# Expert products with the tokens stationary: 512 weight columns streamed, every product split in three

## What was changed

All three expert products now hold the tokens stationary and stream 512 weight columns as three split products. The weights come from HBM in chunks of 128 partitions x 2048 columns (8 KB in a row; the host lays them out so), 12 chunks per block. ACT splits a chunk in one operation (`high`), DVE in one (`low`), and PE runs 12 matmuls on it (`chunk`): eight with the high part, four with the low part. The ring has 3 places of 2048 columns. One sequence of 12 chunks per loop step m: gate(m+1), up(m+1), down(m). Loads wait for the low part of the chunk they replace.

With tokens stationary the result has tokens on the partitions, so mid must be turned for down (`mid_transposes`), and the biases become a matmul: `sel` picks the expert's row out of a split bias table `bhl`. The gain is multiplied into h2 before it is stored. The limits read PSUM straight, 1024 columns at a time. The rows of zeros are stored at the start.

```diff
@@ constants @@
-RING = 4
+NCHUNK = C // 2
+CH = 2 * D
+RING = 3
@@ tensor @@
-            def product(w, arrived, xt, ps, used, b):
-                for c in range(C):
-                    if c % 2 == 0:
-                        pe.wait_ge(arrived[c // 2], 16 * (b + 1))
-                    for f in range(C):
-                        last = mm(ps[f // 4][:, f % 4, :], w[:, c, f * P:(f + 1) * P], xt[:, c, :],
-                                  start=(c == 0 and f % 4 == 0), stop=(c == C - 1), skip_group_check=True)
-                    last.then_inc(used, 1)
+            def mid_transposes(b):
+                pe.wait_ge(mid_ready, b + 1)
+                for c in range(C):
+                    last = tr(t_ps[:, c // 4, (c % 4) * SLOTS:(c % 4 + 1) * SLOTS], mid[:, c * P:(c + 1) * P],
+                              ident[0:SLOTS, 0:SLOTS])
+                last.then_inc(mid_tr, 1)
+
+            def chunk(s, r, k, hi, lo, ps, begin):
+
+                pe.wait_ge(hi_ready, s + 1)
+                for a in range(2):
+                    c = 2 * k + a
+                    for n, x in enumerate((hi, lo)):
+                        for h in range(2):
+                            mm(ps[:, h * HALF:(h + 1) * HALF], x[:, c, :], w_hi[:, r, a * D + h * HALF:a * D + (h + 1) * HALF],
+                               start=(begin and c == 0 and n == 0), stop=False)
+                pe.wait_ge(lo_ready, s + 1)
+                for a in range(2):
+                    for h in range(2):
+                        last = mm(ps[:, h * HALF:(h + 1) * HALF], hi[:, 2 * k + a, :],
+                                  w_lo[:, r, a * D + h * HALF:a * D + (h + 1) * HALF],
+                                  start=False, stop=(k == NCHUNK - 1 and a == 1))
+                last.then_inc(used, 1)
+
+            def biased(ps, base):
+                for h in range(2):
+                    mm(ps[:, h * HALF:(h + 1) * HALF], sel[:, :], bhl[:, base + h * HALF:base + (h + 1) * HALF],
+                       start=True, stop=False)
...
+            with pe.Fori(0, n_blocks - 2) as m:
+                at = lambda j, ring=False: place(m, j, ring)
+                gate(m + 1, at)
+                mid_transposes(m)
+                up(m + 1, at)
+                pe.wait_ge(g_ready, m + 2)
+                slot_sums(m + 3)
+                row_transposes(m + 2)
+                down(m, lambda k, ring=False: place(m, DOWN + k, ring))
@@ scalar @@
+            def high(s_, r, k, b):
+
+                act.wait_ge(w_arr[k], 16 * (b + 1))
+                if not isinstance(s_, int) or s_ >= RING:
+                    act.wait_ge(used, s_ - RING + 1)
+                A(w_hi[:, r, :], slot(k), ACT.Copy).then_inc(hi_ready, 1)
...
+                for j in (3, 4, 5):
+                    high_at(j)
+                mid_high(m)
+                high_at(6)
+                sigmoid(m + 1)
+                for j in (7, 8, 9, 10):
+                    high_at(j)
+                if ahead:
+                    x_high(m + 2)
+                    select(m + 2, e_ahead)
+                for j in (11, 12, 13, 14):
+                    high_at(j)
+                rows_out(m, seq(m, 3 * NCHUNK - 1))
@@ vector @@
+            def low(s_, r, k):
+
+                dve.wait_ge(hi_ready, s_ + 1)
+                v.tensor_tensor(w_lo[:, r, :], slot(k), w_hi[:, r, :].bitcast(F32), ALU.subtract).then_inc(lo_ready, 1)
+            def gate_limit(b, s_):
+
+                dve.wait_ge(used, s_ + 1)
+                if not isinstance(b, int) or b > 0:
+                    dve.wait_ge(sig_ready, b)
+                v.tensor_scalar(gm[:, :], gate_ps, LIMIT, None, ALU.min).then_inc(g_ready, 1)
...
+                low_at(2)
+                middle(m)
+                low_at(3)
+                if ahead:
+                    mark_slots(m + 3, e_look)
+                low_at(4)
+                low_at(5)
+                mid_low(m)
+                gate_limit(m + 1, seq(m, 3))
+                low_at(6)
+                low_at(7)
+                now(m)
+                low_at(8)
+                low_at(9)
+                low_at(10)
+                if ahead:
+                    x_low(m + 2)
+                low_at(11)
+                if ahead:
+                    slot_info(m + 3)
+                up_limit(m + 1, seq(m, 7))
+                low_at(12)
+                up_gated(m + 1)
+                low_at(13)
@@ sync @@
-            def down_in(b, e):
-                for j in range(C // 2):
-                    sp.wait_ge(lo_ready, (b - 1) * UNITS + RING * j + RING)
-                    load(wd, w_down, e, j, wd_in)
...
+                for k in range(NCHUNK):
+                    sp.wait_ge(lo_ready, seq(m, k) + 1)
+                    load(GATE, w_gate, e_next, k)
+                for k in range(NCHUNK):
+                    sp.wait_ge(lo_ready, seq(m, NCHUNK + k) + 1)
+                    load(UP, w_up, e_next, k)
+                down_in(m, e_down)
```

More of the change, by code:

```diff
@@ L285, in encoder_layer, with slot_ps, slot, col @@
         block = ctx.enter_context(nc.Block())
[L287 to L293, removed]
+        gate_ps, up_ps, y_ps = (pair[i][0:SLOTS, :] for i in range(3))
+        t_ps = pair[3][:, :].rearrange("p (b n) -> p b n", b=2)[:, :, 0:4 * SLOTS]
+        def slot_ps(b):
+            return bank[5 if isinstance(b, int) and b in (1, 2) else 0][0:SLOTS, 0:6]
+        GATE, UP, DOWN = 0, NCHUNK, 2 * NCHUNK
+        def slot(k):
+            return W[:, k * CH:(k + 1) * CH]
+        def col(b):
+            return slice(b, b + 1) if isinstance(b, int) else bass.ds(b, 1)
+        def seq(m, j):
+            return 3 * NCHUNK * m + 2 * NCHUNK + j
         @block.sync
@@ L587, in slot_sums @@
                 for t in range(T):
-                    last = mm(slot_ps, onehot[:, t, :], Rcur[:, t, :], start=(t == 0), stop=(t == T - 1))
+                    last = mm(slot_ps(b), onehot[:, t, :], Rcur[:, t, :], start=(t == 0), stop=(t == T - 1))
                 last.then_inc(slot_done, 1)
@@ L625, in down, with up @@
+            def up(b, s):
+                if not isinstance(b, int) or b > 0:
+                    pe.wait_ge(u_ready, b)
+                biased(up_ps, D)
+                for k in range(NCHUNK):
+                    chunk(s(NCHUNK + k), s(NCHUNK + k, True), k, x_hi, x_lo, up_ps, False)
+            def down(b, s):
                 pe.wait_ge(mid_lo_ready, b + 1)
@@ new lines, in rows_out @@
+            def rows_out(b, s_):
+                act.wait_ge(used, s_ + 1)
+                act.wait_ge(now_ready, b + 1)
+                if not isinstance(b, int) or b > 0:
+                    act.wait_ge(scattered, 16 * b)
+                A(y_sb[:, :], y_ps, ACT.Copy, scale=gnow[:, 0:1]).then_inc(y_ready, 1)
+            select(0, 0)
+            x_high(0)
+            for j in (3, 4, 5, 6):
+                high(j, j % RING, j, 0)
+            sigmoid(0)
+            high(7, 7 % RING, 7, 0)
@@ L827, in _, with step, high_at @@
-            high_parts(n_blocks - 1, RING, UNITS)
-            rows_out(n_blocks - 1)
+            def step(m, ahead, e_ahead=None):
+                def high_at(j):
+                    k = j if j < 3 * NCHUNK else (j - 3 * NCHUNK if ahead else j - NCHUNK)
+                    b = m if DOWN <= k and j < 3 * NCHUNK else m + 1
+                    if ahead and j >= 3 * NCHUNK:
+                        b = m + 2
+                    high(seq(m, j), seq(0, j) % RING, k, b)
+                for j in (3, 4, 5):
[11 more added lines that the diff above has]
+                rows_out(m, seq(m, 3 * NCHUNK - 1))
@@ L831, in _ @@
+            with act.Fori(0, n_blocks - 2) as m:
+                e_ahead = act.value_load(tab_ei[0:1, bass.ds(m + 2, 1)], min_val=0, max_val=E - 1)
+                step(m, True, e_ahead)
+            m = n_blocks - 2
+            step(m, False)
+            mid_high(m + 1)
+            high(seq(m, 15), seq(0, 15) % RING, DOWN + 3, m + 1)
+            rows_out(m + 1, seq(m, 4 * NCHUNK - 1))
         @block.vector
@@ new lines, in step, with low_at @@
+            def step(m, ahead, e_look=None):
+                def low_at(j):
+                    k = j if j < 3 * NCHUNK else (j - 3 * NCHUNK if ahead else j - NCHUNK)
+                    low(seq(m, j), seq(0, j) % RING, k)
+                low_at(2)
[22 more added lines that the diff above has]
+                low_at(13)
@@ L1213, in _ @@
+            with dve.Fori(0, n_blocks - 2) as m:
+                e_look = dve.value_load(tab_ei[0:1, bass.ds(m + 3, 1)], min_val=0, max_val=E - 1)
+                step(m, True, e_look)
+            m = n_blocks - 2
+            step(m, False)
+            middle(m + 1)
+            mid_low(m + 1)
+            low(seq(m, 14), seq(0, 14) % RING, DOWN + 2)
+            low(seq(m, 15), seq(0, 15) % RING, DOWN + 3)
+            now(m + 1)
         @block.gpsimd
```

462 lines of the change are left out of this document (213 added, 249 removed).

## What the kernel has to compute

```python
def expert_block(args):                    # xb: tokens of one expert, e: its number
    xb, e = args
    g = xb @ w_gate[e] + b_gate[e]         # (n, 1024) @ (1024, 1024)
    u = xb @ w_up[e] + b_up[e]
    g = jnp.minimum(g, SWIGLU_LIMIT)
    u = jnp.clip(u, -SWIGLU_LIMIT, SWIGLU_LIMIT)
    mid = (u + 1.0) * (g * jax.nn.sigmoid(SWIGLU_ALPHA * g))
    return mid @ w_down[e] + b_down[e]
```

## The kernel as it stood

| | |
|---|---|
| runs, median (lowest to highest) | 1710.31 us (1706.51 to 1721.96) |
| profiled execution, span | 1713.5 us (no other time of it is listed) |
| PE / PEld / DVE / ACT busy | 1657.9 / 1399.9 / 817.8 / 538.4 us |
| HBM read | 433.45 MB |
| mean granted TensorE clock | 0.981 of full speed |

### Its profile

The page is one execution under the profiler, slowest core; times in us unless marked ns, Lnnn a source line. Parts: engine busy times, 40 slices in busy tenths (PEclk is TensorE's granted clock), DMA queues, the critical chain, the costliest instruction groups (busy, mean ns, idle before and its releaser), DMA issues.

```text
span 1713.5 us, 31241 instructions
## 1 busy us (share of the span) xinstructions
PE 1657.9 (97%) x11578; PEld 1399.9 (82%) x11578; DVE 817.8 (48%) x1765; ACT 538.4 (31%) x932; POOL 108.6 (6%) x92
## 2 busy tenths in 40 slices
PE   9997999899999999999999999999999999999995
PEld 4454566558999999999999999999999999999994
DVE  2526566434544445555544444545444445555443
ACT  1214333201333333333333333333333333333332
POOL 0211000000000000000000000000000000000010
PEclk9999989889999999999999999999999999999997
DMA  7005000067999999999999999999999999999961
GB/s 300 1 0 199 5 9 25 26 234 240 333 326 327 332 324 335 331 336 322 343 319 328 329 325 335 334 332 328 328 333 324 329 328 337 331 333 334 331 216 26
DMA packets 116669, 451.01 MB, mean 263 GB/s; under 512 B 7650, under 2 KB 7778, under 8 KB 115618
## 3 DMA queue, kind: packets, MB, share of 16 engines
q1 hardware_dynamic: 107986, 420.10, 66.3%
q0 software_dynamic: 8656, 30.54, 7.3%
HBM read 433.45 MB, written 17.17 MB: 263 GB/s over the span
## 4 chain that ended last, share of the span: by engine, by line
PE 93%; DVE 3%; ACT 1%; issue 1%; DMA 0%; POOL 0%; SPq 0%; ACTq 0%; DVEq 0%; POOLq 0%
PE bank L605 53%; PE bank L397 7%; PE bank L632 7%; PE bank L634 7%; PE bank L633 7%; PE bank L519 2%; PE bank L479 2%; PE bank L596 1%; PE bank L439 1%; PE bank L457 1%; DVE mx L909 1%; PE bank L507 1%; PE bank L375 1%; DMA weights<-in_w_in 0%; ACT weights L724 0%
## 5 line engine op out<-in xcount | busy, mean ns | idle before, releaser
L605 PEld LDWEIGHTS bank<-region,weights 128*128 128x128 f32 x4096 | 462.4, 192 | 3.5
L605 PE MATMUL bank<-V,weights 128*128 128x96 f32 x4096 | 462.7, 275 | 0.0
L605 PE MATMUL bank<-region,weights 128*128 128x96 f32 x4096 | 461.8, 275 | 0.0
L605 PEld LDWEIGHTS bank<-V,weights 128*128 128x128 f32 x4096 | 459.9, 192 | 0.8 <-DVE V L1098 0.8
L1147 DVE TENSOR_TENSOR w_lo<-weights,w_hi 128x512 fp32r<-128x512 f32 x512 | 345.4, 690 | 222.0 <-ACT w_hi L795 221.8
L795 ACT ACTIVATE w_hi<-weights 128x512 fp32r<-128x512 f32 x512 | 312.5, 628 | 312.8 <-PE bank L634 291.9
L1124 DVE TENSOR_TENSOR region<-bank,region 128x384 f32<-128x384 f32 x64 | 32.7, 552 | 375.1 <-PE bank L605 375.1
L632 PE MATMUL bank<-w_hi,mid_hi 128*96 128x512 f32 x512 | 204.2, 399 | 6.2 <-DVE w_lo L1147 6.2
L634 PE MATMUL bank<-w_hi,mid_lo 128*96 128x512 f32 x512 | 202.2, 395 | 0.0
L633 PE MATMUL bank<-w_lo,mid_hi 128*96 128x512 f32 x512 | 201.7, 394 | 0.0
L781 ACT ACTIVATE region<-V 128x768 f32<-128x768 f32 x33 | 27.8, 844 | 397.2 <-PE bank L605 393.2
(11 more groups left out here) (185 smaller groups left out, 1051.4 us busy)
## 6 DMA issues: line engine op xcount, KB each, us to landing
weights<-in_w_gate SPq DMA_DIRECT2D x128, 1024.0 KB, 5.2
weights<-in_w_up SPq DMA_DIRECT2D x128, 1024.0 KB, 7.0
weights<-in_w_down SPq DMA_DIRECT2D x128, 1024.0 KB, 6.7
weights<-in_w_in SPq DMA_DIRECT2D x8, 1152.0 KB, 16.8
weights<-in_w_out SPq DMA_DIRECT2D x1, 4096.0 KB, 22.0
xres<-in_x SPq DMA_DIRECT2D x4, 512.0 KB, 12.0
h_rows<-region POOLq DMA_DIRECT2D x4, 512.0 KB, 3.1
out_rows<-xres POOLq DMA_DIRECT2D x4, 512.0 KB, 4.2
```

What stands on the lines that cost most here:

```text
L605: last = mm(ps[f // 4][:, f % 4, :], w[:, c, f * P:(f + 1) * P], xt[:, c, :], start=(c == 0 and f % 4 == 0), stop=(c == C - 1), skip_group ...
```

## Expected

PE, 97% busy, bounded the old kernel; DVE was to set the new period. 31 periods shortened from 40.5 to 36.5 us, +1.4 and -1 us elsewhere, took 1713.5 to 1589, hence median 1586 us; range 1552 to 1655 us.

## Timing with the edit

The edit saved 7.5% of the run time.

The changed kernel took **1584.11 us** (median of 4 runs, 1574.46 to 1595.87) against 1708.69 us (1706.51 to 1721.96) for the one before: a ratio of 0.9246, interval 0.92 to 0.9293. The forecast was 1586 us. Its own working aimed at a span of 1589 us in the profiled execution, and that span is 1572.0 us. So the median was met more closely than the working deserves, and 17 us have to be found. The profiled execution (1574.46 us, mean granted clock 0.979) was the shortest of the four, and the others had lower clocks (0.963 to 0.972).

What follows compares the result with a forecast made beforehand.

Steps and rivals of the forecast that it cites:

- The matmuls' period: PE's work in one expert-loop period: 148 matmuls at 0.231 us plus transposes and slot sums, 35.7 us.
- DVE's sum: DVE's work in one expert-loop period, from subtractions to slot info: 35.8 us, or 36.5 with a 0.7 us sigmoid wait.
- the loop's turn 0.6 us of issue: Term in DVE's work per period: 0.6 us of issue at the turn of the expert loop.
- PE stays the bound: Rival for the expert loop: PE sets a 35.7 us period, 25 us less, 1561 us in all; chance 0.14.
- DVE sets the period: Main forecast for the expert loop: DVE at 36.5 us exceeds PE's 35.7 and sets the period; chance 0.45.
- PE waiting for low parts: Expected profile sign in the expert loop: PE's waits are released by the low part, each under 1 us.
- PSUM limits: DVE's two gate and up limits reading 1024 PSUM columns: 1.2 us each, 1.13 after overlap, 2.3 us for both.
- The start: Before the loop: no gain counted from faster first gate and up; +1.4 us together with the last row block's h2.
- the queue order: SP's weight loads, issued some 27 us before use and landing in 5 to 7 us: order on that queue costs nothing.
- The end: After the last up: a wait of about 5 us for the last middle, against 6.1 us before, so -1 us.
- DMA as the bound: Rival for the expert loop: a 356 GB/s ceiling makes the period 37.7 us, 1623 us in all; chance 0.12.
- Mutual stalls: Rival: DVE and PE stop each other, 1.5 to 2.5 us more a period, 38.5 us, 1648 us in all; chance 0.21.

Runs made afterwards that it cites:

- the later record: The changed kernel, unaltered, run again beside some of the follow-up experiments: 1575.24 us (1571.46 to 1578.99, 6 runs), ratio 0.9184.
- both floors lowered: The changed kernel without its four bias matmuls per block and with ACT's sigmoid behind the high part of chunk 7: 1559.51 us, ratio 0.9105.

## Review

### Why the prediction was right or wrong

**The matmuls' period** (35.7 us) was right: 35.75, with 0.231 us a matmul in all three products, and 0.60 and 0.64 us for eight transposes.

**DVE's sum was 1.0 us too high, and that turned the order of the two floors.** By starts in the timeline: 12 subtractions of 2.2 us, limits and middle products 1.13 us each, both low parts 1.73, marks 0.88, slot info 1.01, copies 0.12, together 34.7 us; with 0.8 us behind the sigmoid 35.5, which is what the run with a third fewer matmuls measured. The step that failed is "the loop's turn 0.6 us of issue": in the changed kernel the turn stands between two wide subtractions, and they run back to back. Why the gap is gone no run shows. The DVE share of 48% does not explain it, since DVE had been busy for 2.49 us just ahead of it; the turn of before also reads two values of the block table where the changed one reads one. The other 0.5 us of the sum is rounding up, some 0.1 us in each of five terms, and the wait came out 0.1 dearer. So the rival "PE stays the bound" is what happened in the loop, 22.5 us below the forecast (30 x 0.75), and the reason for the forecast ("DVE sets the period") was wrong. The two sums, 35.7 and 36.5 us, lay 2% apart and the second is made of some ten rounded terms: 0.45 against 0.14 was more than that can bear. The sign that the prediction names, PE waiting for low parts, is absent.

**Luck.** The rival that came true had the median at 1561 us, the forecast at 1586, and 1584.11 was measured. The forecast was met because two errors cancel: the span came out 17 us shorter than its sum, and the median lies 12.1 us above the span of the profiled execution, where 3.2 us below was taken over from the kernel before, whose profiled execution was a longer one than its median run. Beside the later record (1575.24 us) the forecast is 11 us too high.

**PSUM limits**: 1.21 us for 1024 columns from PSUM, the upper bound, as taken, where 752 ns is the row for 1024 columns from SBUF. The Trainium skill's rule in "VectorE: DVE Perf Modes", "Why PSUM operands drop a tier", holds in this trace. The 2291 ns of the Trainium skill's same page, "The TRN2 errata", stands beside 2283 measured.

**The start** was priced at +1.4 us and cost 6.0 (422.66 to 428.62 us). The prediction named the queue order and costed it at nothing, because each load comes 27 us before its use. It did not ask who else uses the DMA engines when the loads go out: the gather behind them, with the matmuls waiting for it and starting again at half clock. Issuing the loads after it brought the second gate back to 422.91 us.

**The end**: a stop of "about 5 us" was 6.8, with a first chunk at half clock. It was the middle standing behind the down splits: moved ahead of them, the stop is 3.05 us. From the second gate to the end the sum came to 1165.2 us (1713.5 - 422.66 - 124.6 - 1) and 1143.4 was measured: -21.8, nearly all of it the loop. Together -21.8 + 4.6 = -17 us, the whole difference of the spans.

**DMA as the bound** had 0.12 with a ceiling of 356 GB/s read off a share of 0.93 (the earlier trace rows has 0.92, which makes 360). The loop ran at 358 to 381, and 400 was reached. The Trainium skill's "HBM Reference", "Specifications (TRN2)", gives about 358 GB/s effective for a core and about 425 for one that streams alone; the changed kernel's loop (370 over its whole length) passes the first and stays under the second, which the first loads reach (428 over 10 us).

**Mutual stalls** (0.21, 1.5 to 2.5 us a period): none in the changed kernel. Where both floors are equal 0.35 us a period is lost, and the trace puts it down to the scatter, not to the two engines alone.

### What to carry to other kernels

When two engines' sums come within a few per cent, take each one's work away in turn: one run each gives two floors, and their order decides what every further edit is worth. A gap of "issue" read in one kernel is not a term to carry into the next without a run. Once two floors are level, look for the third: here it was a small transfer that one of the engines waits for. At the seams of a loop, ask of each bulk load which small transfer stands behind it. This change's loop came within about 2% of the forecast, and its cheapest improvement lay in the start and the end.

### What the runs showed that I had not expected

POOL's gather became slow to issue as DVE filled up. Before, with half of DVE's splitting gone, and in the changed kernel (busy us, mean ns):

```profile
L1245 POOL DMA_INDIRECT region<-h_rows,gidx x34 | 31.5, 927 | 1207.2 <-DVE gidx L1088 1207.2
```
```profile
L1356 POOL DMA_INDIRECT xrow<-h_rows,gidx x33 | 67.9, 2057 | 863.2 <-DVE gidx L1184 838.1
```
```profile
L1356 POOL DMA_INDIRECT xrow<-h_rows,gidx x33 | 226.9, 6876 | 742.9 <-DVE gidx L1184 715.2
```

DVE is busy 48%, 58% and 83% of these spans; from issue to landing the median went from 6.7 us by 9.9 to 13.0. In the period shown it is issued at 929.03 us and the transposes want its rows at about 955 (919.21 + 35.75), so in the changed kernel's loop it cost nothing; with both floors lowered, the scatter behind a slow gather came late (above). DVE's share alone does not set it: at the same 83% the mean is 4059 ns with a third fewer matmuls, 4292 without the bias matmuls and 10996 with the old row length. From 870 to 990 us a gather took 4.37 us in the first two of these and 12.1 in the last, and nothing in between. What chooses between the two no run shows, and none separated DVE from the DMA traffic. The cause stays open.
